# A two-layer decoder trunk on eight cores: another order of the first loads, and GpSimd's share of the norms

### What does this kernel compute?

```python
def rmsnorm(x, g):
    return x * lax.rsqrt(jnp.mean(x * x, axis=-1, keepdims=True) + EPS) * g

def conv_ffn(x, w_up, conv_w, conv_b, w_down):
    u = causal_dwconv(x @ w_up, conv_w, conv_b)          # width 3
    return (jax.nn.silu(u[..., :D_FF]) * u[..., D_FF:]) @ w_down

# mlstm_mixer: proj = x @ w_in gives q, k, v, an output gate and 8 gate columns;
# chunk by chunk a matrix state C and a vector n are decayed and updated,
# num = (q k^T * D) v + scale * q C, divided by its denominator, head-normed,
# multiplied by the output gate, and projected by w_out.

for i in range(DEPTH):                                   # DEPTH = 2, D_MODEL = 1024, D_FF = 2816
    x = x + mixers[i % 2](rmsnorm(x, mix_norms[i]), *mix_params[i])
    x = x + conv_ffn(rmsnorm(x, ffn_norms[i]), *ffn_params[i])
return rmsnorm(x, final_norm)
```

### What was edited?

The prefix rows of the last two pieces are loaded one by one; the small constants come in one transfer (`ini`) and are converted on the chip; each later load on GpSimd's queue waits for an earlier one to land (`gates`); the x columns of units 0 to 3 wait for a prefix load or a weight; constants used later come in transfers of their own. From unit 2 on the squares of a unit's norm are ScalarE's and the adds VectorE's. The norms of FFN tiles 1 and 2 take squares from ScalarE and sum them by 8 accumulating matmuls in place of 7 adds and one matmul. The last unit's output projection uses bank 7 in place of 6.

```diff
         def load_x(U):
             c0, n = units[U]["c0"], units[U]["n"]
-            DMA("sp", X[:, :, c0:c0 + n], xmv[:, :, c0:c0 + n], [] if U > 1 else ["xt%d" % (4 - 2 * U)], xkeys(c0, c0 + n), "xld%d" % U,
+            DMA("sp", X[:, :, c0:c0 + n], xmv[:, :, c0:c0 + n], [("xt2", "xt0", "w_v", "w_q")[U]] if U < 4 else [], xkeys(c0, c0 + n), "xld%d" % U,
                 after=xt_keys if c0 >= XH else ())
...
-        DMA("pool", cb[:], cb_d, [], ["cb"], "cb")
-        load_xt(7)
-        DMA("pool", Wg, w0v[:, :, 3072:3080], [], ["w_g"], "w_g")
-        for hf in range(2):
-            DMA("pool", Wqk[:, 4 * hf:4 * hf + 4, 512:1024], w0v[:, 4 * hf:4 * hf + 4, 512:1024], [], ["w_k%d" % hf], "w_k%d" % hf)
+        DMA("sp", ini, ini_d, [], ["ZT7"], "ini")
+        DMA("sp", vec[:, 0:NVE], vec_d[:, 0:NVE], [], ["vec"], "vec")
+        DMA("sp", cf[:, 128:384], cf_d[:, 128:384], [], ["cf"], "cf")
+        for i in (NPC - 1, NPC - 2):
+            if i == NPC - 2:
+                for hf in range(2):
+                    DMA("pool", Wqk[:, 4 * hf:4 * hf + 4, 512:1024], w0v[:, 4 * hf:4 * hf + 4, 512:1024], [], ["w_k%d" % hf], "w_k%d" % hf)
+            DMA("pool", xt[i], xp[128 * i:128 * (i + 1), :], [], [xk(i)], xk(i))
+        CP(cb[:, 0:128], ini[:, 0:128], ["ZT7"], ["cb"])
+        CP(Wg, k3(ini[:, 128:192], KC), ["ZT7"], ["w_g"])
+        gates = [xk(15), "w_k0", "w_k1", "xt_low", "xt6", "xt5", "xt4", "xt3", "xt2", "xt1", "xt0", "w_v", "w_q", "slot1a"]
         for m in range(6, -1, -1):
-            load_xt(m)
-        DMA("pool", Wv, w0v[:, :, 1024:2048], [], ["w_v"], "w_v")
-        DMA("pool", Wqk[:, :, 0:512], w0v[:, :, 0:512], [], ["w_q"], "w_q")
-        DMA("pool", Wo, w0v[:, :, 2048:3072], [], ["slot1a"], "slot1a")
-        DMA("pool", Wout, kview(w0_out), [], ["slot1b"], "slot1b")
+            load_xt(m, gates[6 - m])
+        DMA("sp", vec[:, NVE:NV], vec_d[:, NVE:NV], ["xt4"], ["vec2"], "vec2")
+        DMA("sp", cf[:, 0:128], cf_d[:, 0:128], ["xt4"], ["cft"], "cft")
+        DMA("pool", cb[:, 128:256], cb_d, [gates[6]], ["cbm"], "cbm")
+        DMA("pool", Wv, w0v[:, :, 1024:2048], [gates[7]], ["w_v"], "w_v")
+        DMA("pool", Wqk[:, :, 0:512], w0v[:, :, 0:512], [gates[9]], ["w_q"], "w_q")
+        DMA("pool", Wo, w0v[:, :, 2048:3072], [gates[10]], ["slot1a"], "slot1a")
+        DMA("pool", Wout, kview(w0_out), [gates[11]], ["slot1b"], "slot1b")
...
         MEMSET("dve", lacc, 0.0, ["lacc"])
+        ACT(dab[:, 0:1], lacc[:, 0:1], AF.Ln, ["lacc"], ["dab"], bias=1.0)
...
                     xin, xk, b2 = X[:, kc, c0:c0 + n], xkeys(c0, c0 + n, [kc]), kc % 2
+                    if U < 2:
...
                     if kc == 0:
-                        TT(uacc[:, 0:n], xin, xin, ALU.mult, xk, ["uacc"], eng="pool")
+                        ACT(uacc[:, 0:n], xin, AF.Square, xk, ["uacc"])
                         return
-                    TT(usq[b2][:, 0:n], xin, xin, ALU.mult, xk, ["usq%d" % b2], eng="pool")
+                    ACT(usq[b2][:, 0:n], xin, AF.Square, xk, ["usq%d" % b2])
                     o, ok = (uacc, "uacc") if kc < KC - 1 else (usq[b2], "usq%d" % b2)
-                    TT(o[:, 0:n], uacc[:, 0:n], usq[b2][:, 0:n], ALU.add, ["uacc", "usq%d" % b2], [ok], eng="pool")
+                    TT(o[:, 0:n], uacc[:, 0:n], usq[b2][:, 0:n], ALU.add, ["uacc", "usq%d" % b2], [ok])
...
-                bk = fbank() if U < NU - 1 else 4 + gi % 3
+                bk = fbank() if U < NU - 1 else (4, 5, 7)[gi % 3]
...
-            tail = final and k == 4
+            tail = final and k == 4 or nx["pe"]
...
-                    if nx["act"]:
+                    if nx["act"] or tail:
                         ACT(o[:, 0:n], xin, AF.Square, xk, [ok])
...
         def norm_early(k, keys):
+            nx["pe"] = k > 0
             pre, fin, held[k] = norm_tile(k, V_G + 8, keys)
+            nx["pe"] = False
```

More of the change, by code:

```diff
@@ L31 @@
 V_G = 0
-V_FC = 40
-V_SC = V_FC + 352
-V_HN = V_SC + 32
+V_HN = 40
 V_BG = V_HN + 8
@@ L37 @@
 V_PM = V_FLAG + 1
-NV = V_PM + 1
+NVE = V_PM + 1
+V_FC = NVE
+V_SC = V_FC + 352
+NV = V_SC + 32
 class Instr:
@@ L298, in build_program @@
     cf_d = dt_in("cf", [128, 384])
-    cb_d = dt_in("cb", [128, 256])
+    cb_d = dt_in("cb", [128, 128])
+    ini_d = dt_in("ini", [128, 192])
     w0_in = dt_in("l0_w_in", [D, 3080])
@@ L403, in bcm @@
             return ap.unsqueeze(1).to_broadcast([128, k, w])
-        DMA("sp", vec[:], vec_d, [], ["vec"], "vec")
-        DMA("sp", cf[:], cf_d, [], ["cf"], "cf")
         MEMSET("dve", invd_bf[:], 1.0 / D, ["invd"])
@@ L461, in build_program @@
         kw_keys = ["pkw%d" % i for i in range(NPC)]
-        xt_keys = ["xt%d" % i for i in range(NPC // 2)]
+        xt_keys = ["xt%d" % i for i in range(NPC // 2)] + ["xt_low"]
         ZT_keys = ["ZT%d" % i for i in range(8)]
@@ L474, in build_program, with load_xt, xk @@
             P.alias["Cf%d" % h] = ["pj%d" % (h // 2)]
-        def load_xt(m):
+        def load_xt(m, gate):
             out = X[:, m, XH:XW].bitcast(BF16).rearrange("p (c d) -> p c d", c=2)
-            DMA("pool", out, xp[256 * m:256 * (m + 1), :].rearrange("(c p) d -> p c d", p=128), [], ["xt%d" % m], "xt%d" % m)
+            DMA("pool", out, xp[256 * m:256 * (m + 1), :].rearrange("(c p) d -> p c d", p=128), [gate], ["xt%d" % m], "xt%d" % m)
+        def xk(i):
+            return "xt%d" % (i // 2) if i != NPC - 2 else "xt_low"
         units = [dict(c0=0, n=264, off=PAD, lcs=[0, 128, 256])]
@@ L496, in build_program @@
-        for hf in range(2):
-            DMA("pool", Wqk[:, 4 * hf:4 * hf + 4, 512:1024], w0v[:, 4 * hf:4 * hf + 4, 512:1024], [], ["w_k%d" % hf], "w_k%d" % hf)
-        for m in range(6, -1, -1):
-            load_xt(m)
-        DMA("pool", Wv, w0v[:, :, 1024:2048], [], ["w_v"], "w_v")
-        DMA("pool", Wqk[:, :, 0:512], w0v[:, :, 0:512], [], ["w_q"], "w_q")
-        DMA("pool", Wo, w0v[:, :, 2048:3072], [], ["slot1a"], "slot1a")
-        DMA("pool", Wout, kview(w0_out), [], ["slot1b"], "slot1b")
+        ini = odd[:, 3584:3968].bitcast(F32)
@@ L517, in pre_load @@
             s, i, q = psm[j % 4], NPC - 1 - j, j % 4
-            ACT(pjunk[j % 2], xt[i], AF.Square, ["xt%d" % (i // 2)], ["pj%d" % (j % 2), "pss%d" % q], scale=1.0 / 32.0, accum_out=s["ss"][:, 0:1])
+            ACT(pjunk[j % 2], xt[i], AF.Square, [xk(i)], ["pj%d" % (j % 2), "pss%d" % q], scale=1.0 / 32.0, accum_out=s["ss"][:, 0:1])
             ACT(s["lm"][:, 0:1], s["ss"][:, 0:1], AF.Ln, ["pss%d" % q], ["plm%d" % q], bias=EPS)
@@ L527, in pre_T @@
             for kc in range(KC):
-                TR(bankbf[bk][:, kc * 128:(kc + 1) * 128], xt[i][:, kc * 128:(kc + 1) * 128], ["xt%d" % (i // 2)], ["B%d" % bk])
+                TR(bankbf[bk][:, kc * 128:(kc + 1) * 128], xt[i][:, kc * 128:(kc + 1) * 128], [xk(i)], ["B%d" % bk])
             TT(xT[p], k3(bankbf[bk][:, 0:1024], KC), bcl(vec[:, V_G:V_G + KC], KC, 128), ALU.mult, ["B%d" % bk, "vec"], ["xT%d" % p])
@@ L579, in f @@
                     xin, xk, b2 = X[:, kc, c0:c0 + n], xkeys(c0, c0 + n, [kc]), kc % 2
+                    if U < 2:
+                        if kc == 0:
+                            TT(uacc[:, 0:n], xin, xin, ALU.mult, xk, ["uacc"], eng="pool")
+                            return
+                        TT(usq[b2][:, 0:n], xin, xin, ALU.mult, xk, ["usq%d" % b2], eng="pool")
+                        o, ok = (uacc, "uacc") if kc < KC - 1 else (usq[b2], "usq%d" % b2)
+                        TT(o[:, 0:n], uacc[:, 0:n], usq[b2][:, 0:n], ALU.add, ["uacc", "usq%d" % b2], [ok], eng="pool")
+                        return
                     if kc == 0:
-                        TT(uacc[:, 0:n], xin, xin, ALU.mult, xk, ["uacc"], eng="pool")
+                        ACT(uacc[:, 0:n], xin, AF.Square, xk, ["uacc"])
                         return
-                    TT(usq[b2][:, 0:n], xin, xin, ALU.mult, xk, ["usq%d" % b2], eng="pool")
+                    ACT(usq[b2][:, 0:n], xin, AF.Square, xk, ["usq%d" % b2])
                     o, ok = (uacc, "uacc") if kc < KC - 1 else (usq[b2], "usq%d" % b2)
-                    TT(o[:, 0:n], uacc[:, 0:n], usq[b2][:, 0:n], ALU.add, ["uacc", "usq%d" % b2], [ok], eng="pool")
+                    TT(o[:, 0:n], uacc[:, 0:n], usq[b2][:, 0:n], ALU.add, ["uacc", "usq%d" % b2], [ok])
                 return f
@@ L692, in CS @@
             A = sm["A"]
-            MM(banks[7][:, 264:268], tri, sm["l4"], True, True, ["cf", "l4%d" % cp], ["B7"])
+            MM(banks[7][:, 264:268], tri, sm["l4"], True, True, ["cft", "l4%d" % cp], ["B7"])
             MM(banks[7][:, 268:272], ones_f, sm["l4"], True, True, ["cf", "l4%d" % cp], ["B7"])
@@ L727, in S @@
                    ["kT%d_%d" % (pr, h), "qT%d_%d" % (pr, h)], ["B3"])
-            TT(k3(SmT[cp], 4), k3(banks[3][:], 4), bcm(maskc, 4, 128), ALU.mult, ["B3", "cb"], ["SmT%d" % cp])
+            TT(k3(SmT[cp], 4), k3(banks[3][:], 4), bcm(maskc, 4, 128), ALU.mult, ["B3", "cbm"], ["SmT%d" % cp])
         def NUM(c):
```

(23 more changed lines are left out.)

### What did one profiled run look like?

The page is one execution under the profiler, slowest core; times in us unless marked ns, Lnnn a source line. Parts: engine busy times, 40 slices in busy tenths (PEclk is TensorE's granted clock), DMA queues, the critical chain, the costliest instruction groups (busy, mean ns, idle before and its releaser), DMA issues.

```text
span 1597.4 us, 29940 instructions; the slowest of 8 cores (1593.8 to 1597.4 us)
## 1 busy us (share of the span) xinstructions
PE 1530.8 (96%) x9907; PEld 919.8 (58%) x9947; DVE 1183.6 (74%) x2232; ACT 787.4 (49%) x1563; POOL 496.7 (31%) x567
## 2 busy tenths in 40 slices
PE   3998999999799999999999999999999999999996
PEld 2655778778455555555555555555555555555553
DVE  1726767766898877787889765578977788888785
ACT  2525655555654444353467422345643444444676
POOL 3223444501722222221354400123421322222464
PEclk9999999999999999999999999999999999999998
DMA  9981000004350700700520240430410410700114
GB/s 169 180 157 37 2 2 2 2 1 57 56 88 1 119 1 1 103 17 1 73 35 1 34 73 1 66 54 1 67 35 1 65 35 1 119 1 1 43 43 127
DMA packets 52264, 74.81 MB, mean 47 GB/s; under 512 B 2064, under 2 KB 40336, under 8 KB 52112
## 3 DMA queue, kind: packets, MB, share of 16 engines
q0 software_dynamic: 38272, 55.66, 23.4%
q1 hardware_dynamic: 13840, 17.23, 4.0%
HBM read 120.16 MB, written 8.39 MB: 80 GB/s over the span
## 4 chain that ended last, share of the span: by engine, by line
PE 89%; DVE 4%; issue 2%; ACT 2%; DMA 2%; POOL 0%; DVEq 0%; ACTq 0%; POOLq 0%
PE B L335 88%; DVE CX L365 2%; DMA RA<-l_w_in 2%; ACT SC L351 1%; PE B L339 1%; DVE SC L355 1%; DVE SC L365 0%; DVE X L365 0%; DVE RA L355 0%; DVE X L355 0%; ACT L351 0%; ACT RA L351 0%; ACT B L351 0%; POOL SC L355 0%; DVE CX L360 0%
## 5 line engine op out<-in xcount | busy, mean ns | idle before, releaser
L335 PE MATMUL B<-CX,RA 128*128 128x413 bf16 (+3 forms) x5760 | 991.0, 325 | 17.7 <-DVE SC L365 7.2
L335 PEld LDWEIGHTS B<-CX,RA 128*128 128x128 bf16 x5760 | 560.3, 98 | 396.4 <-issue 27.5
L365 DVE SCALAR_TENSOR_TENSOR SC<-B,vecs,SC 128x411 f32<-128x411 f32 (+1 forms) x880 | 551.8, 643 | 78.5 <-ACT SC L351 40.7
L355 POOL TENSOR_TENSOR SC<-SC 128x411 bf16<-128x411 bf16 (+7 forms) x353 | 337.1, 958 | 680.8 <-ACT SC L351 385.3
L351 ACT ACTIVATE SC<-B,vecs 128x411 f32<-128x411 f32 (+2 forms) x448 | 308.6, 693 | 419.9 <-PE B L335 416.9
L335 PE MATMUL B<-SC,RA 128*128 128x411 bf16 (+3 forms) x2372 | 425.9, 327 | 1.1 <-DVE SC L355 1.1
L355 DVE TENSOR_TENSOR X<-X,B 128x411 f32<-128x411 f32 (+3 forms) x436 | 250.7, 582 | 107.3 <-PE B L335 104.3
L335 PEld LDWEIGHTS B<-SC,RA 128*128 128x128 bf16 x2372 | 229.8, 98 | 163.4 <-issue 1.3
L351 ACT ACTIVATE SC<-SC 128x411 bf16<-128x411 f32 (+8 forms) x484 | 195.2, 418 | 57.7 <-DVE SC L365 44.5
L351 ACT ACTIVATE SC<-B 128x512 bf16<-128x512 f32 (+8 forms) x128 | 67.1, 526 | 168.7 <-PE B L335 157.7
L351 ACT ACTIVATE SC<-X 128x411 bf16<-128x411 f32 (+6 forms) x152 | 87.1, 595 | 42.8 <-DVE X L355 28.2
(11 more groups left out here) (69 smaller groups left out, 721.7 us busy)
## 6 DMA issues: line engine op xcount, KB each, us to landing
RA<-l_w_up POOLq DMA_DIRECT2D x10, 1536.0 KB, 20.3
RA<-l_w_down POOLq DMA_DIRECT2D x5, 1536.0 KB, 31.9
X<-xm SPq DMA_DIRECT2D x7, 1024.0 KB, 14.8
RA<-l_w_in POOLq DMA_DIRECT2D x7, 1024.0 KB, 17.4
RA<-l_w_up POOLq DMA_DIRECT2D x4, 1280.0 KB, 17.8
y<-X SPq DMA_DIRECT2D x3, 1644.0 KB, 8.4
X<-xp POOLq DMA_DIRECT2D x8, 512.0 KB, 33.5
RA<-l_w_in POOLq DMA_DIRECT2D x2, 2048.0 KB, 72.2
```

The costliest lines, as they stand in the source:

```text
L335: P.add("pe", lambda e: e.matmul(out, lhsT=lhsT, rhs=rhs, start=start, stop=stop), reads, writes, cost=cost or max(0.026, free(out) / 2400.0))
L355: P.add(eng, lambda e: e.tensor_tensor(out=out, in0=in0, in1=in1, op=op), reads, writes, cost=cost)
L365: P.add("dve", lambda e: e.scalar_tensor_tensor(out=out, in0=in0, scalar=scalar, in1=in1, op0=op0, op1=op1), reads, writes, cost=0.16 + 0. ...
```

### How long did it take before?

| what | value |
|---|---|
| time, median of 3 runs | 1597.83 us (1597.47 to 1598.69) |
| the profiled execution, time and span of its slowest core | 1598.9 us, 1597.4 us |
| busy share: TensorE, VectorE, ScalarE, GpSimd | 96%, 74%, 49%, 31% |
| the chain that ended last, largest shares | TensorE 89%, VectorE 4%, ScalarE 2%, DMA 2% |
| TensorE's granted clock, all cores | 0.992 to 0.993 of full speed |
| TensorE's waits until 470 us, largest | 14.8 us for the first `xp` rows, 8.2 us for columns of `l0_w_in` |

### What did the forecast say?

The prediction took TensorE, busy for 96% of the span, as the bound; start 10, mixer 1 and hand-over 5 less 2.5 us for matmuls gave about 14 us, so 1584 us, range 1575 to 1593 us.

### What happened to the run time?

The kernel now needs 1.3% less time.

| kernel | time | ratio to before |
|---|---|---|
| before | 1597.47 us, median of 5 (1596.84 to 1598.69) | |
| after | 1576.11, 1577.58 and 1578.27 us | 0.9873 [0.9859, 0.9887] |

The ratio is worth 20.3 us of 1598 (1598 x 0.0127). The prediction was 1584 us, so the direction held and the size was 6 us short. Both kernels have executions in which the cores of one die show a lower granted clock and take longer; these are left out of every ratio, and as the trace of the experiment with the norms alone is of such an execution on cores 4 to 7, numbers of it come from cores 0 to 3.

The account below looks back on a forecast made before the run.

Parts of the forecast that it names:

- The start: First 40 us: fewer loads sharing the DMA engines bring the k projection 11 us earlier; 10 us counted as kept.
- The rival: Mixer: held-back x columns and ScalarE's squares make TensorE wait 1 to 2 us per unit, about 1602 us; slower given 0.06.
- The mixer: Mixer from the third unit on: VectorE shortens without GpSimd, but TensorE is busy either way; 1 us gained.
- The hand-over: Mixer to FFN, 400 to 440 us: two norms by ScalarE and TensorE may recover 5 us; 14 wide matmuls cost about 2.5.

Follow-up runs that it names:

- the experiment with the norms alone: Kernel before with its old loads, but units 2 to 7 and FFN tiles 1 and 2 normed without GpSimd, and the new bank: 0.9942 [0.9924, 0.996], 9.3 us gained.

### Why was the prediction right on the direction and 6 us short?

The main cause of the outcome is at the start. In the kernel before, the x columns of the mixer's third and fourth unit, 2 MB that TensorE doesn't need in its first 100 us, depended on nothing and were issued at 1.97 us; the queue that carried them had 43% of the DMA engines in the first 25 us (6% once they wait), while TensorE stood waiting for k weights of 1 MB. Making these x loads wait (and those of the first two units a little longer), and nothing else, in the kernel before moved the first k projection from 25.22 to 15.87 us and saved 8.5 us of the 20.3 (ratio 0.9947 [0.9929, 0.9965]); giving them back their old waits in the kernel after lost 8 us, and with them the whole lead that TensorE has over the kernel before at 90 us (0.1 us left of 8.9). The rest is the norms off GpSimd, about 8 us in two places (3.5 us for those of the units, 4.7 for those of the tiles), and some 3 to 4 us that the other waits bring: without the waits on GpSimd's loads alone the kernel gained 16.6 us in place of 20.3.

Point by point:

- *The start: transposes at about 9 us, k projection at about 14 us, 10 us kept.* Right in size: 8.21 and 12.95 us; TensorE does 25.1 us of work in the first 40 us in place of 15.5, and is 8.9 us ahead at 90 us. The reason given, that so many transfers share the engines that those needed first land late, was right too, but it stopped short. I took the whole set of the new waits for the cause; the runs leave most of it to one line, the waits of x. With the waits on GpSimd's own loads taken away the k projection starts at 12.61 us, no later than with them. With the small first pieces but the old waits of x the transposes start at 8.65 us, and nothing is gained by 90 us. The view that would have shown it is SyncE's timeline of the kernel before, with two loads of x at 1.97 us.
- On this, the Trainium skill, page "DMA: Bandwidth & Descriptors", section "Issuing engines are not separate DMA queues", says that transfers started by different engines run on the same 16 DMA engines and interleave. The trace agrees: 2 MB on SyncE's queue held up the weights on GpSimd's by 9.35 us (25.22 against 15.87 us, on the slowest core of each run).
- *The rival: the held-back x columns and ScalarE's squares make TensorE wait 1 to 2 us in each unit, 1602 us.* It did not come. Between 140 and 390 us the kernel after gains 1.4 us on the kernel before, and none of TensorE's waits between 60 and 400 us names a transfer. I had counted the held-back x as the danger of the change, and it was its largest gain.
- *A term that the sum lacked: the norm of unit 0.* About 2.8 us of TensorE's lead are gained between 95 and 115 us. With all waits in place the matmul of that norm stands at 80.22 us in a long run of matmuls, in place of 101.93 us behind it, so its 8 applies (6.08 us) are hidden; before, TensorE waited for the last of them one by one. Without the waits on GpSimd's loads, where that matmul comes at 91.68 us, this gain is gone. It is a matter of the order in which the program puts its instructions (a kernel with that order and the old waits of x has the gain too, 2.9 us), and reading the diff alone could not have shown it.
- *The mixer: 1 us, for TensorE was as busy with GpSimd as without.* This is the step that failed. It holds for the steady part (1.4 us in 250): the multiplications by which VectorE applies a unit's norm (applies) no longer run beside GpSimd and fall from 753 to 501 ns, 14.3 us in all over 56 of them (40.2 to 25.9), but VectorE now does 36 adds of 425 ns, 15.3 us. It does not hold at the one place where the second unit's applies ran beside GpSimd's squares for the third: TensorE had waited 3.02 us behind applies of 0.78 us (0.42 us without GpSimd), and its granted clock averaged 0.93 over 25 us, 1.75 us lost. 4.1 us came from there; by the runs, the units' norms off GpSimd are worth 3.5 us (15.6 us gained with them and the new loads, 12.1 with the new loads alone). I had judged the mixer by two stretches in its middle, and the stall lies at its beginning.
- *The hand-over: 5 us recovered, 2.5 us spent on 14 wide matmuls.* The mechanism was right and the term too small: 4.4 us net by the trace of one core, 4.7 us by the runs, against 2.5. The 14 wide matmuls, which sum the squares on TensorE, cost what was counted: 0.18 us each, 2.5 us. So the recovery is about 7 us. On that core TensorE's waits at the hand-over sum to 8.5 us before (5.25, 1.83, 1.13 and 0.31) and to 3.0 us after (the longest 1.12), and the granted clock rises from 0.95 to 1.00 over 35 us (1.75 us). The clock's part was missing from my term.
- *Why GpSimd's work hurts VectorE.* That VectorE is slow beside GpSimd was read rightly from the rows. A kernel whose GpSimd does products that nobody reads lengthened VectorE's applies from 501 to 617 ns and its adds from 425 to 586 ns, and took 1588.2 us, 10 us more than the whole change. So contention lengthens VectorE's work without any result that comes late; how much of the 10 us is its price is not shown, as the order of TensorE's instructions moved in that kernel and its clock fell at the hand-over on 7 of 8 cores. The Trainium skill, page "SBUF — State Buffer", section "SBUF: two separate sides", has a mechanism: VectorE and GpSimd have a pair of ports in common, and whichever of a GpSimd instruction and a VectorE instruction with two inputs in SBUF (or in a mode that uses both ports) starts first holds it to its end. The trace agrees: 0.42 us against 0.78 for such an apply, and 4-element operations of 0.16 us that take 0.92 us where GpSimd's instructions take about 1 us each, while VectorE's instructions with an input in PSUM kept theirs in the same stretch (0.63 us for 411 elements at 409.94 us of the kernel before).

Left open: how much of the gains from the norms is contention and how much a new order of instructions, as every kernel with other norms also has another order. At the hand-over the trace of the kernel before speaks against sums that came late from GpSimd: between 399.23 and 411.83 us VectorE stood idle for 0.1 us at most at a time, its instructions beside GpSimd took 5.3 us more than the same ones undisturbed (applies of 0.65 us, 4-element operations of 0.16 us), and the matmul that reads GpSimd's last sum came at 414.70 us, after both long waits of TensorE had ended (404.98 and 411.98 us). No run separates the two: the kernel with the unread products had none left there.

### What carries over to other kernels?

Look at what is issued in the first microseconds and isn't needed then: a load without any dependency goes out as soon as its queue comes to it (here at 1.97 us) and takes its share of the DMA engines from the loads that TensorE waits for; one wait on it may be worth more than any order among the urgent loads (8.5 us here, against some 3.6 for the rest of the new loads). Before an engine's work is moved, look at the borders of its stage, not only at the stage's middle: here the middle was flat, and each border held a stall of some microseconds with a dip of the clock behind it. Moving work off GpSimd also shortens VectorE's instructions beside it that have two inputs in SBUF (14.3 us over 56 of them here), but VectorE must have room for what it takes over (15.3 us of adds).

### What did the runs show of the hardware that I had not expected?

A short stall of TensorE in the middle of the kernel has an echo in its clock. Behind the wait of 3.02 us in the kernel before the granted clock fell on 7 of 8 cores (0.93 over 25 us), behind that of 5.25 us on all 8 (0.90 to 0.95 over 35 us); in the kernel after, without these waits, it was 1.00 on all 8 in both stretches. The clock's two levels are 2.4 and 1.2 GHz, so these means are 3.5 to 7 us at the lower one (25 x 0.07 x 2; 35 x 0.10 x 2), of which half is lost while TensorE has work: a wait of 3 to 5 us cost up to about half as much again. It does not always take so long a wait: with the waits of GpSimd's loads taken away, the clock fell on 6 of 8 cores near two waits of 0.55 and 0.61 us, which in the kernel after, with the same two waits, it did on none; with the unread products on GpSimd it fell there on 7 of 8, with the old waits of x on 5. So a part of the gain at the hand-over, the clock's, hangs on more than these waits, and the runs do not show on what.

Some 4-element operations of VectorE, 0.16 us by themselves, took 0.82 to 0.92 us beside GpSimd, whose instructions took about 1 us each there; others kept 0.16 us in the same stretch (one with an input in PSUM at 400.19 us, a reciprocal at 404.75 us of the kernel before). In proportion such small operations lose the most: 0.7 us on 0.16, against 0.1 to 0.8 us on the 0.65 us of an apply of 411 elements.
